# Opening norm with one value for each token, and five pieces of mixing work moved earlier, in an eight-core decoder layer

### What does this kernel compute?

```python
h = x + 0.5 * swiglu(rms_norm(x, norm_ffn1), w1, w3, w2)      # first feed-forward
n = rms_norm(h, norm_mix); z = n @ w_in
y = concat(rwkv7_group(z[:, :1792]), chunked_sgu_group(z[:, 1792:]))
h = h + y @ w_out                                             # mixing
h = h + 0.5 * swiglu(rms_norm(h, norm_ffn2), ...)             # second feed-forward
h = h + sigmoid(rms_norm(h, norm_ple) @ w_ple_gate) * (p @ w_ple)
out = rms_norm(h, norm_final)
# rms_norm(x, g) = x * rsqrt(mean(x*x, axis=-1) + 1e-6) * g
# rwkv7_group: per token S = S*d - (S kk)(kk*a)^T + v k^T, y = S r, for 8 heads of 64
```

### Which lines change?

In the opening, the squares become the stationary operand and a column of 1/width the moving one, so that the mean squares of a half come out as 4 columns of 128 tokens on the partitions (64 instructions of one column where there were 16 of 512). The root and the reciprocal then work on 128x4 values, and `spread_x`, a matmul of the broadcast values with the identity, puts them back as 128x512 in PSUM, from where the scaling reads them. On ScalarE the first root comes before the second half's squares and the high parts of the second weights; on VectorE the sums and low parts of the second weights come behind the first scalings. On TensorE both halves' means and spreads still stand before the first product.

In the mixing, four steps (own tiles 4 and 5, turn and gram of chunk 4) are put among the inversion steps of the first half, at one inversion step less per step of other work (2.0 for 2.6); own tiles 7 and 8 and the turn and gram of chunk 5 are put before the chain's first step, and what was behind them in the chain moves up.

```diff
--- before.py
+++ after.py
@@ -145,17 +145,18 @@
     early = [p_turned[1], own_tiles[1], values[1]]
     for c in range(2, half):
         early += [turned[c], gram[c], own_tiles[c], p_turned[c], values[c]]
-    steps += merge(early, sub[0], 2.6)
-    steps += [("place", c) for c in range(half)]
-    late = [own_tiles[4], turned[half], gram[half], own_tiles[5], p_turned[half], values[half], own_tiles[6]]
-    steps += merge(late, sub[1][:10], 1.5)
-
-
-
-
-    fills = [[[turned[half + 1]], [own_tiles[7], gram[half + 1]], [p_turned[half + 1], own_tiles[8]]],
-             [[values[half + 1]], [own_tiles[9], turned[half + 2]], [gram[half + 2], p_turned[half + 2]]],
-             [[own_tiles[10], values[half + 2]], [own_tiles[11]], [("own_r",), own_tiles[12]]],
+    early += [own_tiles[4], turned[half], own_tiles[5], gram[half]]
+    steps += merge(early, sub[0], 2.0)
+    steps += [own_tiles[6], ("place", 0), p_turned[half], ("place", 1), values[half], own_tiles[7], ("place", 2), ("place", 3)]
+    late = [turned[half + 1], own_tiles[8], gram[half + 1]]
+    steps += merge(late, sub[1][:10], 3.4)
+
+
+
+
+    fills = [[[], [p_turned[half + 1]], [own_tiles[9]]],
+             [[values[half + 1]], [own_tiles[10], turned[half + 2]], [gram[half + 2], p_turned[half + 2]]],
+             [[values[half + 2]], [own_tiles[11]], [("own_r",), own_tiles[12]]],
              [[turned[half + 3]], [gram[half + 3]], []],
              [[values[half + 3]], [("gate_sig",)], [own_q[0], ("gelu",)]],
              [[], [], [("own_gate",)]],
@@ -402,7 +403,7 @@
         up_high = [place_at(f"up_high{w}", kb, [P, 7, NB]) for w, kb in enumerate((152, 108))]
         up_low, up_full = ([place_at(f"{name}{w}", kb, [P, 7, NB], dt) for w, kb in enumerate((166, 122))]
                            for name, dt in (("up_low", F32R), ("up_full", F32)))
-        x_rs = place_at("x_rs", 32, [P, 2, NB], F32)
+        x_rs = place_at("x_rs", 32, [P, 2, NB // P], F32)
         x_sq = [place_at(f"x_sq{i}", kb, [P, 4, NB], F32) for i, kb in enumerate((40, 56, 96, 196))]
         warm = sb("warm", [P, 1])
         early_own = a_own[:].rearrange("p k c -> p (k c)")
@@ -524,7 +525,7 @@
         high_done, w_split = sem("high_done"), sem("w_split")
 
 
-        x_in = {k: sem(f"x_{k}") for k in ("scaled", "sum", "high", "low")}
+        x_in = {k: sem(f"x_{k}") for k in ("scaled", "sum", "high", "low", "rstd")}
         up_loaded = [[sem(f"up_loaded{w}{f}") for f in range(2)] for w in range(2)]
         ffn = {k: sem(f"ffn_{k}") for k in ("done", "sum", "high", "low", "copied", "read", "silued", "hid", "stored", "added")}
         unit_in = {k: sem(f"unit_{k}") for k in ("high", "low")}
@@ -1085,11 +1086,21 @@
 
             def mean_squares(h):
 
+                if h > 0:
+                    pe.wait_ge(norm["rooted"], h)
                 for k in range(KD):
                     pe.wait_ge(norm["squared"], h * X_PARTS + k // 2 + 1)
-                    done = mm(psum[:, 4 + h, :], inv_width[:].to_broadcast([P, P]), x_sq[2 * h + k // 4][:, k % 4, :],
-                              k == 0, k == KD - 1)
+                    for b in range(NB // P):
+                        done = mm(psum[:, b, 0:1], x_sq[2 * h + k // 4][:, k % 4, b * P:(b + 1) * P], inv_width[:],
+                                  k == 0, k == KD - 1)
                 done.then_inc(norm["spread"], 1)
+
+            def spread_x(h):
+
+                pe.wait_ge(norm["inverted"], h + 1)
+                for b in range(NB // P):
+                    done = mm(psum[:, 4 + h, b * P:(b + 1) * P], x_rs[:, h, b:b + 1].to_broadcast([P, P]), ident[:], b == 0, b == NB // P - 1)
+                done.then_inc(x_in["rstd"], 1)
 
             def up_product(v, p):
                 w = v % 2
@@ -1558,6 +1569,7 @@
             pe.wait_ge(made, 8)
             for h in range(HALVES):
                 mean_squares(h)
+                spread_x(h)
             for v, p in UP_ORDER:
                 up_product(v, p)
             for c, k, h in DOWN_ORDER:
@@ -1622,7 +1634,7 @@
 
             def root_x(h):
                 act.wait_ge(norm["spread"], h + 1)
-                act.activation(x_rs[:, h, :], psum[:, 4 + h, :], ACT.Sqrt, bias=rms_eps[:]).then_inc(norm["rooted"], 1)
+                act.activation(x_rs[:, h, :], psum[:, 0:NB // P, 0], ACT.Sqrt, bias=rms_eps[:]).then_inc(norm["rooted"], 1)
 
             def high_plain(p, k, h):
 
@@ -1973,14 +1985,15 @@
             high_up(0, 2)
             for q in range(1, X_PARTS):
                 square_x(0, q)
-            for piece in range(3):
-                high_up(1, piece)
-            for q in range(2):
-                square_x(1, q)
             root_x(0)
+            high_up(1, 0)
+            square_x(1, 0)
+            high_plain(1, 0, 0)
+            square_x(1, 1)
+            high_up(1, 1)
+            high_up(1, 2)
             for q in range(2, X_PARTS):
                 square_x(1, q)
-            high_plain(1, 0, 0)
             root_x(1)
             high_plain(2, HK, 0)
             copy_first(0)
@@ -2079,9 +2092,9 @@
 
             def scale_x(h, k):
 
-                dve.wait_ge(norm["inverted"], h + 1)
+                dve.wait_ge(x_in["rstd"], h + 1)
                 dve.scalar_tensor_tensor(out=xs[:, k, half(h)], in0=xs[:, k, half(h)], scalar=vec("norm_ffn1", k),
-                                         in1=x_rs[:, h, :], op0=ALU.mult, op1=ALU.mult).then_inc(x_in["scaled"], 1)
+                                         in1=psum[:, 4 + h, :], op0=ALU.mult, op1=ALU.mult).then_inc(x_in["scaled"], 1)
 
             def block(k, h):
                 return xs[:, k:k + HK, half(h)]
@@ -2503,18 +2516,19 @@
             up_sums(0)
             for piece in range(3):
                 low_up(0, piece)
-            up_sums(1)
-            for piece in range(3):
-                low_up(1, piece)
             dve.wait_ge(vecs_ready, 16)
             invert_x(0)
-            for k in range(HK + 2):
+            for k in range(HK):
                 scale_x(0, k)
+            up_sums(1)
             low_plain(1, 0, 0)
-            for k in range(HK + 2, KD):
+            low_up(1, 0)
+            for k in range(HK, KD):
                 scale_x(0, k)
+            low_up(1, 1)
             invert_x(1)
             low_plain(2, HK, 0)
+            low_up(1, 2)
             for k in range(HK, KD):
                 scale_x(1, k)
             for k in range(2):
```

### What did one profiled run look like?

How to read it: one execution, slowest core, us unless ns; L and a number is a source line. 1 busy time by engine, 2 the same in 40 slices (tenths; PEclk the granted TensorE clock), 3 DMA queues, 4 the chain that set the end, 5 groups by cost and what they waited for, 6 DMA issues and landing times.

```text
span 1159.6 us, 16143 instructions; the slowest of 8 cores (1148.5 to 1159.6 us)
## 1 busy us (share of the span) xinstructions
PE 1099.7 (95%) x6472; PEld 904.9 (78%) x6472; DVE 698.5 (60%) x969; ACT 419.1 (36%) x541; POOL 54.5 (5%) x64
## 2 busy tenths in 40 slices
PE   3889999999999999899999999999998899999997
PEld 1667888888888888688888888767777899888785
DVE  4997675766776765524324253525858764656887
ACT  4333223313331322222021144354563234337666
POOL 0000000000000000000000023000011200110000
PEclk9899999999999999899999999999999899989999
DMA  7012222232313223842141212110035553699980
GB/s 233 19 55 73 96 87 70 76 109 73 110 73 109 76 70 117 242 167 91 37 163 55 75 44 64 42 38 17 5 74 142 134 130 75 193 344 314 342 329 19
DMA packets 56030, 132.85 MB, mean 115 GB/s; under 512 B 29035, under 2 KB 31083, under 8 KB 50708
## 3 DMA queue, kind: packets, MB, share of 16 engines
q1 hardware_dynamic: 53296, 124.14, 33.5%
q10 hardware_dynamic: 2660, 7.67, 2.5%
HBM read 116.59 MB, written 15.20 MB: 114 GB/s over the span
## 4 chain that ended last, share of the span: by engine, by line
PE 78%; DVE 11%; ACT 4%; issue 3%; DMA 3%; SPq 1%; POOL 0%; DVEq 0%; ACTq 0%
PE psum L1071 18%; PE psum L1072 18%; PE psum L1073 18%; PE psum L1067 16%; PE psum L1062 2%; PE psum L1064 2%; PE psum L1063 2%; DVE sub_t L2295 1%; DVE sub_x L2299 1%; DMA up_full<-in_ffn_up 1%; ACT high_slot L1895 1%; DMA xl_scr<-sub_n 1%; DVE low_slot L2460 1%; DVE xs L2083 1%; DMA x_low<-xl_scr 1%
## 5 line engine op out<-in xcount | busy, mean ns | idle before, releaser
L1071 PE MATMUL psum<-b_high,up_high 128*128 128x512 f32 x616 | 242.7, 394 | 9.5 <-DVE up_low L2133 3.7
L1072 PE MATMUL psum<-b_low,up_high 128*128 128x512 f32 x616 | 242.0, 393 | 0.0
L1073 PE MATMUL psum<-b_high,up_low 128*128 128x512 f32 x616 | 241.9, 393 | 0.0
L1071 PEld LDWEIGHTS psum<-b_high,up_high 128*128 128x128 f32 x616 | 117.0, 190 | 36.3 <-issue 7.5
L1071 PE MATMUL psum<-unit_high,down_high 128*128 128x512 f32 x352 | 138.1, 392 | 5.1 <-DVE down_low L2168 5.1
L1616 ACT ACTIVATE up_high<-up_full 128x1024 fp32r<-128x1024 f32 (+1 forms) x66 | 76.8, 1194 | 179.6 <-DVE up_full L2127 137.4
L1072 PE MATMUL psum<-unit_low,down_high 128*128 128x512 f32 x352 | 137.9, 392 | 0.0
L1073 PE MATMUL psum<-unit_high,down_low 128*128 128x512 f32 x352 | 137.7, 391 | 0.0
L1073 PEld LDWEIGHTS psum<-b_high,up_low 128*128 128x128 f32 x616 | 117.0, 190 | 24.9
L1072 PEld LDWEIGHTS psum<-b_low,up_high 128*128 128x128 f32 x616 | 117.1, 190 | 24.3
L2133 DVE TENSOR_TENSOR up_low<-up_full,up_high 128x1024 fp32r<-128x1024 f32 (+1 forms) x66 | 90.4, 1398 | 3.4 <-ACT up_high L1616 1.0
(11 more groups left out here) (321 smaller groups left out, 1635.2 us busy)
## 6 DMA issues: line engine op xcount, KB each, us to landing
slot<-in_tail SPq DMA_DIRECT2D x17, 2048.0 KB, 14.5
up_full<-in_ffn_up SPq DMA_DIRECT2D x44, 512.0 KB, 3.9
unit_full<-hid_scr SPq DMA_DIRECT2D x11, 1024.0 KB, 7.8
hid_scr<-stage SPq DMA_DIRECT2D x10, 1024.0 KB, 3.9
down_full<-in_ffn_w SPq DMA_DIRECT2D x16, 512.0 KB, 5.4
raw<-in_w_in ACTq DMA_DIRECT2D x13, 512.0 KB, 5.0
raw<-in_w_in SPq DMA_DIRECT2D x9, 512.0 KB, 4.0
xs<-in_xT SPq DMA_DIRECT2D x8, 512.0 KB, 13.3
```

Source lines behind the costliest of these rows:

```text
L1071: pe.matmul(acc, weights_high, high, start=first, stop=False)
L1072: pe.matmul(acc, weights_high, low, start=False, stop=False)
L1073: return pe.matmul(acc, weights_low, high, start=False, stop=last)
```

### What were the times without the change?

| | us |
|---|---|
| median of 3 runs | 1157.26 |
| range of the runs | 1156.21 to 1157.85 |
| the profiled execution | 1161.42 |
| its span on the slowest core (core 1) | 1159.6 |

### Did it help?

Run time went up by 2.0%.

| | us |
|---|---|
| median after | 1181.1 |
| median before, in the same series | 1157.46 |
| ratio after to before | 1.0201, 95% interval 1.0182 to 1.0220 |
| span of the profiled execution, slowest core | 1178.3 (core 2) |

The change is about 23 us slower. Executions in which one die was disturbed are left out of the comparisons, and where few others are left, the four cores of their other die are compared too.

What follows compares the result with a forecast made beforehand. TensorE was taken to wait for VectorE in the opening and mixing, with the second inversions and their way through DRAM limiting the mixing's gain. 1157.3 - 1 (opening) - 3 (mixing) = 1153.3 us, range 1148.5 to 1158.5.

Steps and rivals of the forecast that it cites:

- four steps of other work put among the first half's inversions make its blocks 1.9 us later: Mixing, first inversions: four added steps put some 1.9 us on VectorE, so the first blocks come that much later.
- the second half's inversions start sooner: Mixing, VectorE: the second inversions start sooner; they and their way through DRAM limit the gain to about 3 us.
- moved work fills TensorE's wait for a masked gram: Mixing, TensorE: moved steps fill the 5.0 us wait, and about 8 us of work moves ahead of the chain.
- the clock behind a wait: Mixing, TensorE: before the change it works at the lower clock after the first wait; no size given for new waits.
- the opening gains 1 us: Opening: VectorE ends its work 0 to 3 us sooner; TensorE waits for it later anyway, so about 1 us gained.
- The way to the other side: Short instructions at lower clock, first product 5 us or more late, mixing's gain lost: about 1160 us; slower had chance 0.16.

### Why was the prediction wrong?

The prediction was 1153.3 us, faster, with 1158.5 as its upper bound; the kernel took 1181.1 us, 2.0% more than before. It took 1 us off for the opening and 3 us off for the mixing. Alone, the opening cost 2.8 us (ratio 1.0024, 1.0007 to 1.0040) and the mixing's order 19.6 us (ratio 1.0169, 1.0147 to 1.0192).

**The main cause.** The mixing's new order makes VectorE late with the inversions of the 32x32 blocks, TensorE waits for what VectorE owes it, and with five of these waits TensorE is granted 1.2 GHz in place of 2.4, for 3 to 14 us each. The stretch from the end of the input projection to the end of the chain took 148.6 us before and 167.8 after. TensorE's idle time in it rose by 8.8 us (11.5 to 20.3) and its time at the lower clock by 27.9 us (8.9 to 36.8). Both halves of this were changed by themselves, in the kernel with the mixing's new order alone. With VectorE's inversions put early again, GpSimd's work on own tiles held back behind the first of them, and TensorE's order kept, the mixing's cost fell from 1.69% to 0.58%, about 13 us, and the stretch was 13.9 us shorter; holding back GpSimd's work alone had made it 2.1 us shorter and the kernel no faster. With nothing moved and most of the waits filled by useless products, the time at the lower clock fell from 38.9 to 9.5 us and the stretch by 10.8 us; in the whole change the same added products took 8.5 us off it. The two shares overlap, since the late inversions make the waits that the clock follows.

**Step: four steps of other work put among the first half's inversions make its blocks 1.9 us later.** Wrong. The inversions ended 6.9 us later (46.2 to 53.1 us into the stretch). The 1.9 us of work was right, but own tile 4 also releases 7 us of GpSimd work, which before ran beside the second half's first inversion steps and now ran beside the first half's last ones: five steps took 1.07 to 1.22 us in place of 0.2 to 0.3, and the 62 steps 25.8 us in place of 21.2. With that work held back the inversions ended 4.4 us sooner. The Trainium skill, page "SBUF — State Buffer", section "Who interferes with whom", says that a VectorE instruction with two SBUF inputs contends with a GpSimd instruction that reads SBUF, and not with one that only writes it. The trace agrees with both: five of the steps beside GpSimd's tensor work took 1.07 to 1.22 us, and those beside its four memsets of 0.9 us each, earlier in the same inversions, took 0.42 us, as steps of the same widths did ahead of the memsets and behind them.

**Step: the second half's inversions start sooner.** Wrong in sign, and the largest miss. They started 12.1 us later (49.1 to 61.2) and ended 18.0 us later (84.3 to 102.3). In the list they had stood behind one own tile (a product by TensorE that VectorE takes over); now they stand behind own tiles 6 and 7, the values of chunk 4 and the turn of chunk 5. VectorE goes in order, so it sat idle, as the timeline of VectorE after the change shows:

```profile
914.78 0.28 DVE L2372 TENSOR_TENSOR z_own<-psum,rs 128x128 f32<-128x128 f32 x1
921.50 0.29 DVE L2372 TENSOR_TENSOR z_own<-psum,rs 128x128 f32<-128x128 f32 x1 [6.44 <-PE psum L1068]
921.71 1.07 DVE L2298 COPY sub_u<-sub_n 128x1024 f32<-128x1024 f32 x1
```

The 6.4 us before own tile 7 is the time in which the first half's blocks go through DRAM. Before, VectorE used it for the second half. The last inversion steps then stood behind copies of what TensorE's chain makes, and TensorE was at the lower clock at that time, so that VectorE waited for TensorE as well, 5.7 us at this place:

```profile
956.56 0.41 DVE L2321 COPY x_up<-psum 32x256 f32<-32x256 f32 x1 [5.69 <-PE psum L1068]
```

The prediction had counted what TensorE gains from work moved ahead and had not followed VectorE's order through the same list.

**Step: moved work fills TensorE's wait for a masked gram.** Eight steps went earlier in all (the title says five), four among the first inversions and four ahead of the chain. The wait of 5.0 us did shrink to 1.7. But the 8 us of TensorE work that went ahead of the chain was then missing from it, where it could have covered a part of the wait for the second half's blocks: that wait was 7.1 us on the profiled core, and before it was 0.4. Even with VectorE early the kernel is 0.58% slower than before. That this rest comes from the work missing in the chain is argued, as TensorE's old order was not tried with the other parts of the new one.

**Step left out: the clock behind a wait.** The prediction named the lower clock before the change and did not ask what new waits would do to it. On the profiled core five waits, of 1.7, 3.5, 2.4, 1.65 and 7.1 us, came with 3.3, 6.8, 3.4, 13.7 and 13.7 us at the lower clock, so that the length of the wait does not set them. Behind the wait of 1.65 us for one masked gram 16 instructions on `rates_keys` and `x_up` took 3.67 us in place of 2.00; of the last 13.7 us, 2.8 lie in the wait of 7.1 us and 10.9 behind it. The Trainium skill, page "TensorE: Matmul & The Clock Gate", section "Terms", gives the penalty as the time at the lower clock times the share of pulses left out. By that an estimate is half of 27.9 us, 14 us, for the whole change. In the mixing alone, filling the waits took 29.4 us off the time at the lower clock, 14.7 us by the same estimate, and the stretch was 10.8 us shorter: somewhat less, and part of the low time is itself waiting.

**Step: the opening gains 1 us.** Wrong. The reciprocals did go (3.35 to 0.18 us each). A half's mean of 64 short instructions was put at 7.6 to 14.6 us and took 13.8, near the upper end, for both halves. So the first half's mean, forecast to end at 24 to 28 us, ended at 28.8. The first product was put at 41.5 to 45 us and started at 49.9 on the profiled core, since the second mean's last 48 instructions took 10.4 us and stood, with its spread, ahead of it; its own operand was there at 39.3 us. Of that delay, 9 us in the median of the cores, about half was given back later in the opening: with the opening alone the input projection ended 4.3 us later, and the kernel took 2.8 us more. The way to the other side that the prediction named, a first product 5 us or more late, did happen, and its price of 1160 us is what the opening took by itself; the mixing was given no loss of its own there. Putting the second mean behind the first product was not tried.

**Open.** How much of the loss is idle time and how much is clock can't be split further, since the runs that changed one changed the other too. With VectorE early again the mixing's new order still costs 0.58% of the kernel's time, and this rest was not taken apart.

### What carries over to other kernels?

When steps of one list are moved, follow each in-order engine through the list by itself: a step that helps TensorE also stands in front of what VectorE could have done, and what it releases on a third engine runs at a new place. Keep the engine that makes the next stage's operands busy while a transfer is under way, and keep enough work behind for TensorE to cover that transfer. In a stretch of small matmuls, price a new wait of TensorE by what the granted clock does behind it, not by its length alone.

### What did the runs show of the hardware?

- Filling TensorE's waits with useless products made the kernel faster: with 52 products of 128x128 added, the work from the end of the input projection to the end of the chain took 158.2 us in place of 169.0.
- A wait of 1.65 us was followed by 13.7 us at 1.2 GHz, although TensorE was busy throughout ahead of it and had no wait in them. A wait of 1.71 us earlier in the same trace was followed by only 3.3 us.
- Instructions with one moving column are not short: 13.79 us for 64, 0.216 us each; each brings a weight load of 128 columns. At the full clock sixteen of the same shape took 1.8 us before the change, 0.11 us each.
- The clock column of the profile is not to be trusted at the very start: in the kernel after it shows 1.00 from 15 to 53 us, while products of 128x512 take 0.63 us each from 50 to 53 us, as at the lower clock, and 0.39 us behind that.
- VectorE steps of 0.2 to 0.3 us took 1.07 to 1.22 us beside GpSimd work that reads SBUF.
